# Order of small work on ScalarE and VectorE between weight splits, in a four-layer transformer kernel

**Trace summary.** One profiled execution on the slowest core, in us unless ns is written; L12 is line 12 of the kernel. 1 busy time (PEld: TensorE's weight loads), 2 busy tenths in 40 slices (PEclk: granted clock), 3 DMA queues, 4 the chain that ended last, 5 costly groups with the idle time before them and its releaser, 6 DMA issues.

```text
span 1103.9 us, 16620 instructions
## 1 busy us (share of the span) xinstructions
PE 1080.7 (98%) x6347; PEld 920.5 (83%) x6347; DVE 742.9 (67%) x1295; ACT 614.5 (56%) x1026; POOL 62.1 (6%) x80
## 2 busy tenths in 40 slices
PE   9999999999999999999999999999999999999997
PEld 7898778888888987888888887898988778989886
DVE  4789688667666888776776675674455656844555
ACT  5765754434436756654344444856556448566572
POOL 1010100000000100110000000004000000040000
PEclk9999999999999999999999999999999999999999
DMA  9943255655666543356556545654444446544431
GB/s 281 261 150 96 96 161 186 196 192 163 199 203 209 174 115 115 98 170 199 182 175 210 191 152 170 191 153 135 131 135 134 129 158 191 153 127 126 150 125 66
DMA packets 89004, 177.99 MB, mean 161 GB/s; under 512 B 8797, under 2 KB 21005, under 8 KB 88925
## 3 DMA queue, kind: packets, MB, share of 16 engines
q1 hardware_dynamic: 88397, 175.79, 50.9%
q10 hardware_dynamic: 528, 1.14, 0.3%
HBM read 175.86 MB, written 1.05 MB: 160 GB/s over the span
## 4 chain that ended last, share of the span: by engine, by line
PE 79%; DVE 10%; ACT 5%; issue 4%; DMA 1%; POOL 0%; ACTq 0%; DVEq 0%; POOLq 0%
PE bank L819 18%; PE bank L821 17%; PE bank L820 17%; PE bank L887 11%; PE bank L889 5%; DVE w_lo L1730 3%; PE bank L922 2%; DVE xn L1973 2%; PE bank L973 1%; ACT w_hi L1356 1%; PE bank L1020 1%; PE bank L1290 1%; PE bank L1030 1%; PE bank L1029 1%; PE bank L996 1%
## 5 line engine op out<-in xcount | busy, mean ns | idle before, releaser
L1730 DVE TENSOR_TENSOR w_lo<-raw,w_hi 128x1024 fp32r<-128x1024 f32 (+1 forms) x320 | 386.2, 1219 | 233.2 <-ACT w_hi L1356 230.6
L1356 ACT ACTIVATE w_hi<-raw 128x1024 fp32r<-128x1024 f32 (+1 forms) x320 | 331.2, 1052 | 168.4 <-PE bank L821 93.1
L819 PE MATMUL bank<-w_hi,h_parts 128*128 128x512 f32 (+1 forms) x448 | 181.6, 405 | 4.3 <-DVE w_lo L1730 2.9
L887 PE MATMUL bank<-h_parts,w_hi 128*128 128x512 f32 x512 | 181.3, 397 | 1.1 <-DVE arena L2077 0.7
L821 PE MATMUL bank<-w_hi,h_parts 128*128 128x512 f32 (+1 forms) x448 | 174.4, 389 | 0.0
L820 PE MATMUL bank<-w_lo,h_parts 128*128 128x512 f32 (+1 forms) x448 | 174.1, 389 | 0.0
L889 PE MATMUL bank<-h_parts,w_lo 128*128 128x256 f32 x512 | 143.5, 280 | 0.0
L887 PEld LDWEIGHTS bank<-h_parts,w_hi 128*128 128x128 f32 x512 | 96.1, 188 | 25.4 <-issue 2.0
L819 PE MATMUL bank<-h_parts,w_hi 128*128 128x256 f32 x384 | 112.2, 292 | 0.0
L820 PE MATMUL bank<-h_parts,w_hi 128*128 128x256 f32 x384 | 108.5, 283 | 0.0
L821 PE MATMUL bank<-h_parts,w_lo 128*128 128x256 f32 x384 | 108.5, 283 | 0.0
(11 more groups left out here) (297 smaller groups left out, 1554.5 us busy)
## 6 DMA issues: line engine op xcount, KB each, us to landing
raw<-in_w_in SPq DMA_DIRECT2D x144, 512.0 KB, 3.8
raw<-in_w_ff SPq DMA_DIRECT2D x128, 512.0 KB, 4.3
raw<-in_w_out SPq DMA_DIRECT2D x40, 512.0 KB, 3.4
raw<-in_w_in SPq DMA_DIRECT2D x8, 404.0 KB, 4.5
xn<-in_cmp_w SPq DMA_DIRECT2D x8, 256.0 KB, 4.8
x_sb<-in_x SPq DMA_DIRECT2D x4, 256.0 KB, 5.5
mix<-in_cmp_w SPq DMA_DIRECT2D x4, 256.0 KB, 6.5
gain<-in_cmp_w SPq DMA_DIRECT2D x4, 256.0 KB, 4.6
```

Of the source, the lines that this page charges most:

```text
L819: pe.matmul(out_ap, s_hi, m_hi, start=start, stop=False, **kw)
L887: pe.matmul(ps[:, :].rearrange("p (a t) -> p a t", a=2), hi[:, kk, f], h_parts[:, :, k, :], start=k == 0, stop=False, skip_group_check=True)
L1356: act.activation(slot(w_hi, u), slot(raw, u), ACT.Copy).then_inc(hi_ready, 1)
L1730: dve.tensor_tensor(slot(w_lo, u), slot(raw, u), slot(w_hi, u).bitcast(F32), ALU.subtract)\
```

**Old kernel.**

- median of 3 runs: 1105.51 us
- the profiled execution: 1105.71 us, span 1103.9 us
- TensorE matmuls: 1080.7 us busy, 98%
- VectorE: 742.9 us busy, 67%
- ScalarE: 614.5 us busy, 56%
- GpSimd: 62.1 us busy, 6%
- share of the chain that ended last: PE 79%, DVE 10%, ACT 5%, issue 4%
- granted TensorE clock: 0.996 of full speed

**Reference program.**

```python
# block one, the end of a layer
h = rmsnorm(x, norm_ffn[l])
u = jnp.square(jax.nn.relu(h @ w_ff1[l]))            # 1024 -> 4096
x = x + u @ w_ff2[l]

# block two, a layer
h = rms_norm(x, g_pre)
p = h @ w_in                                         # 1024 -> 6152
qa, ka, va, ga, qs, ks, vs, gs, qf, kf, vf, gf, ff = jnp.split(p, split_at, axis=-1)   # 12 of 512, and 8
ya = merge(diff_attention(rope(qa), rope(ka), va, lam, lambda_init, subln)) * jax.nn.silu(ga)
yb = merge(stick_breaking_attention(qs, ks, vs)) * jax.nn.silu(gs)
yc = merge(forgetting_attention(qf, kf, vf, jnp.cumsum(log_sigmoid(ff + f_bias)))) * jax.nn.silu(gf)
y = jnp.concatenate([ya, yb, yc], axis=-1) @ w_out   # 1536 -> 1024
x = x + rms_norm(y, g_post)
```

**Modification.** Three moves of the order; no computation is added or removed. In block two the step that empties a gate's banks stands behind the attention steps of its unit instead of in front of them. The diagonal of the inverse norms is written at unit 3 instead of unit 5, where only the row's matmuls stay. In block one, at the first group of feed-forward units, VectorE does one weight remainder fewer ahead before the four sums, and catches up behind them.

```diff
+    late_lo = set()
@@ def ff1(t)
             for c in range(4):
                 done(("ff1", l, t, c))
+                if t == 0:
+                    at_unit["ff1", l, t, c] -= 1
+            if t == 0:
+                late_lo.add(("ff1", l, t, 3))
             step("square", l, t)
@@ def side2(p)
             if p == 1:
                 step("stats", 4 + l)
+            if p == 3:
+                step("r_diag", 4 + l)
             if p == 5:
                 single(0, "r_row", 4 + l)
@@ the projection units of block two
                     proj_unit(1, l, w_in_2[l], j, bp, q, 6144, "vector")
-                if q == 3:
+                if q == 3 and j % 4 != 3:
                     step("evac", 1, l, j)
                 side2(4 * bp + q)
+                if q == 3 and j % 4 == 3:
+                    step("evac", 1, l, j)
@@ VectorE, block one
                     if s in unit_no:
-                        split_to(unit_no[s] + AHEAD)
+                        split_to(unit_no[s] + AHEAD - (s in late_lo))
@@ VectorE, block two
-                    elif kind == "r_row":
+                    elif kind == "r_diag":
                         factor_diag(s[1])
```

**After the run.** Change in run time: +0.24%.

The changed kernel takes 1108.77 us in the median (1106.5 to 1111.92, 20 runs), the kernel before 1105.43 us (1104.16 to 1109.23, 20 runs). The ratio over all executions is 1.0024, with an interval of 1.0017 to 1.0031: slower by about 2.7 us.

A forecast was written before the change was run, and what follows sets the result against it. The prediction took TensorE, busy for 98% of the span, to bound the kernel where the change acts. It summed 1.5 us saved and 0.9 us lost to 0.6 us less, 1104.9 us, range 1102.6 to 1107.2.

The forecast's parts named there:

- the silus of the first two gates: Block two, first two gates: moving the silus brings no TensorE wait; nothing, or a few tenths saved for the stick-breaking exponentials.
- The last gate: Forgetting heads' exponentials before the gate's silu: 1.5 us wait removed, 2.4 us wait for bank 2 added; 0.9 us lost.
- one way in which the kernel could get slower: VectorE, waiting for the last silu, is held two microseconds longer per layer; its later remainders and masks come late: 1108 us.
- The diagonal two units sooner and the sums in front of a remainder: Inverse-norm matmuls' 1.0 us wait goes, and most of the first feed-forward product's 0.7 us; together about 1.5 us saved.

**Why the prediction was wrong.**

**The main cause.** The forecast said that the silus of the first two gates cost nothing, "followed by no wait of TensorE on them, since their banks are needed four units later". That is the step that failed. The prediction counted only the idle time that TensorE already had in front of a moved instruction, and that says what a move can win, not what it can lose. The banks were indeed not waited for; what was late is the work that stands behind the silu in ScalarE's queue. A silu that stood in a gap, while ScalarE would have waited for TensorE's transpose anyway, was put behind the instruction that waits. ScalarE then idled 1.93 us, and the 4.0 us from the first table load to the end of the second came after it. The next exponentials were 1.9 us late, and TensorE waited 1.1 us for the combined weights of the second head pair at the first gate and 1.0 us at the second gate for the stick-breaking scores. With the silus alone moved the kernel took 1110.47 us, against 1105.01 us for the kernel before, ratio 1.0050 (1.0037 to 1.0063); with only the first gate's moved 1107.61 us, ratio 1.0025 (1.0014 to 1.0036), half of that. In the traces the two early gates cost 1.35 and 0.9 us per layer, 4.5 us of the 5.2 us of all gates.

A lower clock is not the cause. Among executions at a mean granted clock of 0.997 or more, the spans average 1102.7 us before (16 executions), 1105.1 with the whole change (6), 1108.3 with the silus alone moved (4), 1100.6 with all of the change but the silus' move (7) and 1105.6 with the first gate's silu alone moved (7).

The Trainium skill, "PSUM — Partial Sum Buffer", section "Engine vs sequencer instructions", says that ScalarE, VectorE and GpSimd take their queues strictly first in, first out. The trace agrees: ScalarE had nothing else to do, and the table load, which reads no bank, did not pass the waiting copy in the 1.93 us.

**The last gate was right in kind, and nearly in size.** It was to lose 0.45 us per layer: the wait of 0.73 us for the exponentials gone, a wait of 1.2 us for the bank of the output projection come. The trace shows the bank's wait at 0.97 us and a net 0.35 us. With this silu alone moved the kernel took 1106.58 us, ratio 1.0014 (1.0004 to 1.0025), which holds both sizes. The prediction had named one way in which the kernel could get slower, to 1108 us: a VectorE held up behind that silu. It did not happen: VectorE idled 2.0 us longer and TensorE did not wait for it. That the time came out near 1108 us has another reason.

**The gains were there, and larger than said.** The diagonal two units sooner and the sums in front of a remainder were put at 1.5 us together, from the waits of matmuls. Alone they brought the kernel to 1103.20 us, ratio 0.9976 (0.9966 to 0.9985), 2.65 us. The term was mis-sized, because a gap on the page is shorter than the time that is lost. In a steady flow the matmuls overlap: one starts 0.16 us before the modelled end of the one before it (167.19 against 167.07 and 0.28). In front of the feed-forward product of the first layer the page counts 0.34 us from that end, but the product came 0.50 us late, and its weight load (PEld) stood idle for 0.64 us:

```profile
167.07 0.28 PE L889 MATMUL bank<-h_parts,w_lo 128*128 128x256 f32 x1
...
167.19 0.40 PE L887 MATMUL bank<-h_parts,w_hi 128*128 128x512 f32 x1
...
167.78 0.28 PE L889 MATMUL bank<-h_parts,w_lo 128*128 128x256 f32 x1
168.37 0.19 PEld L887 LDWEIGHTS bank<-h_parts,w_hi 128*128 128x128 f32 x1 [0.64 <-issue]
168.40 0.47 PE L887 MATMUL bank<-h_parts,w_hi 128*128 128x512 f32 x1 [0.34 <-DVE arena L2077]
```

Compared matmul by matmul, TensorE of the kernel that has only these two changes gains 0.57 and 0.62 us on the kernel before at this product, and 0.53 and 1.00 us at the row of inverse norms, in the two layers: 2.7 us in all, where the gaps added up to 1.7 us and the forecast had 1.5.

**The sum.** The two terms, 5.5 us lost by the silus (0.50% of 1105) and 2.65 us won by the rest, give 2.9 us slower, where 2.7 us are measured. The forecast had 0.9 lost and 1.5 won. The range ended 1.6 us under the median: two missed gates of about 2.3 us per layer, 4.5 us in all, are more than the 1.2 us by which the gains were underrated.

**What to carry to other kernels.**

In an engine that works in order, an instruction whose inputs are ready belongs in front of one that has to wait. Before a step is moved behind others, look at what the engine waited for in the place where it would go, and follow not only who needs its result but what now stands behind it in the queue. When a move is repeated at several places, price each place from its own rows: here the place for which the reordering could be argued was the cheap one of three. The busy shares (ScalarE 56%) say nothing of this.

**What the runs showed of the hardware.**

The changed kernel's times spread by 5 us, and the granted clock goes with it: executions at a mean clock of 0.998 have spans of 1104.9 and 1105.4 us, those at 0.993 have 1109.4 and 1110.1 us. In the profiled executions TensorE falls to the lower of its two levels, 1.2 GHz, behind a stretch in which it had little to do, and not in every execution. In block one its matmuls wait 2.3 us for VectorE, and it was busy for 1.7 of 4 us there. In the kernel before (windows: stretch, us, busy time and instructions by engine, PEclk, DMA share, GB/s):

```profile
112.00:116.00 4.00, 1.74 (x13) 1.31 (x12) 3.79 (x9) 3.94 (x6) 0.00 (x0) 0.99 0.40 114
116.00:120.00 4.00, 4.00 (x17) 3.55 (x17) 1.33 (x3) 3.94 (x5) 0.00 (x0) 0.58 0.15 62
```

In the kernel after, whose order is the same there:

```profile
112.00:116.00 4.00, 1.72 (x13) 1.33 (x12) 3.83 (x8) 3.97 (x5) 0.00 (x0) 1.00 0.43 136
116.00:120.00 4.00, 3.68 (x21) 2.85 (x20) 1.32 (x3) 3.93 (x5) 0.00 (x0) 1.00 0.11 43
```

And with the silus alone moved, where it lasted longer:

```profile
112.00:116.00 4.00, 1.73 (x9) 1.54 (x9) 3.53 (x7) 3.95 (x6) 0.00 (x0) 0.83 0.42 136
116.00:120.00 4.00, 4.00 (x16) 3.61 (x16) 1.66 (x2) 3.94 (x5) 0.00 (x0) 0.50 0.02 8
120.00:124.00 4.00, 4.00 (x21) 3.37 (x21) 1.74 (x3) 3.04 (x4) 1.89 (x2) 0.81 0.68 209
```

By the remainders' starts around them, against kernels that did not fall there, the fall in the kernel before cost 0.6 us and the longer one 2.2 us. At 440 us, in the second layer of block one, the executions of before and after both fell, the one with the silus alone for longer again, and the one with only the last gate's silu moved did not. The fall at 116 us is part of why the profiled spans of before and after differ by 1.0 us only, while the medians differ by 3.3 us.

The clock is on record for 20 executions of the changed kernel and for 29 of the kernel before, those beside the experiments. At a mean clock of 0.997 or more the spans average 1105.1 and 1102.7 us, 2.4 us apart, which fits the 2.7 us of the ratio. At 0.994 or less were 9 of the 20, but only 5 of the 29, which can make the difference of medians larger. Whether the new order brings the lower clock about, or chance did in so few executions, stays open. The effect of the change has been read from ratios over many executions and from steps inside the traces for that reason.

A table load took 1.28 us at every gate, and the activation behind it started 1.30 us after the load did (769.84 behind 768.54, at the second gate of the kernel before). The Trainium skill, "ScalarE: Activation LUTs", section "What ACT_TABLE_LOAD costs", gives about 1283 ns for the load, with which the trace agrees, and some 1380 ns of drain beside it, 2.66 us for a switch. No such drain shows here: in the kernel after the load starts at 1059.10, when the exponentials' last read, begun at 1058.89 and 0.19 us long, had ended.
